# First modulation on TensorE, uneven convolution groups, and a convolution norm merged into its output projection

### What is the reference?

```python
sh1, sc1, g1, sh2, sc2, g2 = jnp.split(silu(c) @ w_mod + b_mod, 6)      # token modulation
csh1, csc1, ... = jnp.split(silu(c_ctx) @ w_mod + b_mod, 6)             # context modulation
hc = modulate(rmsnorm(ctx, norm1_g), csh1, csc1)                        # 256 x 1024
hx = modulate(rmsnorm(x, norm1_g), sh1, sc1)                            # 512 x 1024
q, k, v, u, ga, gc = split(hx @ w_in)                                   # 1024 -> 5632; k and v of hc too

def conformer_conv(u, lw):
    a, b = jnp.split(u, 2, axis=-1)
    g = a * jax.nn.sigmoid(b)
    g = depthwise_conv(g, conv_dw)                                      # 31 taps, 1024 channels
    g = layernorm(g + conv_b, conv_ln_g, conv_ln_b)
    return jax.nn.silu(g) @ w_conv_o
...
merged = sigmoid(ga) * (attend(q, k, v) @ w_attn_o) + sigmoid(gc) * conformer_conv(u, lw)
x = x + g1 * (merged @ w_out)
# then a product-key expert layer, and a second block of two layers with a dense and a routed
# feed-forward; these take over 90% of the time and are not touched
```

### What was edited?

- The 16 modulation slabs come in another layout and are multiplied on TensorE by both conditions at once (two moving columns), into one PSUM bank; VectorE adds the bias straight from there. The conditions come as 16 columns of the small vectors, so the 1 MB of broadcast condition rows is not loaded at the start. The sums of squares go between the slabs.
- The convolution pairs of the projection are followed by 3, 2, 3, 2, 3, 2, 3 and 6 other slabs instead of 3 each.
- The sum over channels that the layernorm's mean needs is built on GpSimd tile by tile during the projection, and TensorE sums it over partitions with one matmul at the end instead of eight.
- The norm has no block of its own: it is at the head of `conv_out`, whose first four slabs start tile by tile, and ScalarE issues the first four modulation row loads before it.

```diff
-CONV_EVERY = 5
 W_IN_OTHERS = list(range(8)) + list(range(28, 44))
-W_IN_ORDER = [8, 9, 10, 11] + [t for c in range(8) for t in [20 + c, 12 + c] + W_IN_OTHERS[3 * c:3 * c + 3]]
+W_IN_BETWEEN = (3, 2, 3, 2, 3, 2, 3, 6)
+W_IN_PARTS = [(c, part, sum(W_IN_BETWEEN[:c]) + part - 2) for c in range(8) for part in range(2 + W_IN_BETWEEN[c])]
+W_IN_ORDER = [8, 9, 10, 11] + [W_IN_OTHERS[other] if part > 1 else 20 + c - 8 * part for c, part, other in W_IN_PARTS]
...
+        mods = self.side[:, 2, 0:2 * MODS]
...
+                act.dma_start(self.vectors[:], d["vectors"]).then_inc(sig("vectors_loaded").sem, 16)
                 act.dma_start(self.x[:], d["x"]).then_inc(arrived.sem, 16)
                 act.dma_start(self.consts[:], d["consts"]).then_inc(loaded.sem, 16)
                 act.dma_start(self.ctx_in[:], d["ctx"]).then_inc(sig("ctx_loaded").sem, 16)
-                act.dma_start(self.vectors[:], d["vectors"]).then_inc(sig("vectors_loaded").sem, 16)
                 act.dma_start(self.small[:], d["small"]).then_inc(sig("small_loaded").sem, 16)
-                act.wait_ge(conded.sem, conded.at(16))
-                for who in range(2):
-                    act.activation(self.crow[:, who, :], self.crow[:, who, :], ACT.Silu).then_inc(ready.sem, 1)
+                act.wait_ge(sig("vectors_loaded").sem, sig("vectors_loaded").at(16))
+                act.activation(s.conds[:], self.vec("conds", 0, 2 * KT), ACT.Silu).then_inc(ready.sem, 1)
                 act.wait_ge(arrived.sem, arrived.at(16))
...
             def _(pe):
-                pe.wait_ge(loaded.sem, loaded.at(16))
-                for n, (src, squares, width) in enumerate(sources):
+                pe.wait_ge(ready.sem, ready.at(1))
+
+                def slab(i):
+                    pe.wait_ge(self.landed[i % SLOTS], 16 * (i // SLOTS + 1))
+                    for k in range(KT):
+                        mm = pe.matmul(mods[:, 2 * i:2 * i + 2], self.wslab(i % SLOTS, k), s.conds[:, 2 * k:2 * k + 2], start=k == 0, stop=k == KT - 1)
+                    mm.then_inc(self.slab_used, 1)
+
+                def square_sum(n):
+                    src, squares, width = sources[n]
                     for k in range(KT):
                         pe.wait_ge(squared.sem, squared.at(KT * n + k + 1))
                         mm = pe.matmul(self.side[:, n, 0:width], self.const("ones"), squares[:, k, 0:width], start=k == 0, stop=k == KT - 1)
                     mm.then_inc(summed.sem, 1)
+                for i in range(MODS):
+                    slab(i)
+                    if i == SLOTS:
+                        pe.wait_ge(loaded.sem, loaded.at(16))
+                        square_sum(0)
+                    elif i == 3 * SLOTS - 1:
+                        square_sum(1)
 
             @block.vector
             def _(dve):
-                def dots(i):
-                    dve.wait_ge(self.landed[i % SLOTS], 16 * (i // SLOTS + 1))
-                    slab, product = self.ring[i % SLOTS][:, 0:D], s.gates[:, 2 * (i % KT):2 * (i % KT) + 2, :].rearrange("p a n -> p (a n)")
-                    if i >= KT:
-                        dve.wait_ge(self.slab_used, i - KT + 1)
-                    dve.tensor_tensor_reduce(product, slab, self.crow[:, 0, :], 1.0, 0.0, ALU.mult, ALU.add, self.mod[:, i, 0:1])
-                    dve.tensor_tensor_reduce(slab, slab, self.crow[:, 1, :], 1.0, 0.0, ALU.mult, ALU.add, self.mod[:, i, 1:2]).then_inc(self.slab_used, 1)
-
...
@@ -576,19 +583,14 @@
                     dve.wait_ge(inverted.sem, inverted.at(n + 1))
                     for k in range(KT):
                         dve.tensor_tensor(squares[:, k, 0:width], src[:, k, 0:width], inverses[n], ALU.mult).then_inc(scaled.sem, 1)
-                dve.wait_ge(ready.sem, ready.at(2))
-                for i in range(MODS - SLOTS):
-                    dots(i)
                 inverse(0)
+                products(0)
                 inverse(1)
-                products(0)
                 products(1)
-                for i in range(MODS - SLOTS, MODS):
-                    dots(i)
                 dve.wait_ge(sig("vectors_loaded").sem, sig("vectors_loaded").at(16))
                 dve.wait_ge(self.slab_used, MODS)
-                dve.tensor_tensor(self.mod[:, 0:MODS, :], self.mod[:, 0:MODS, :], self.vec("b_mod", 0, MODS).unsqueeze(2).to_broadcast([P, MODS, 2]),
-                                  ALU.add).then_inc(self.taken, MODS)
+                dve.tensor_tensor(self.mod[:, 0:MODS, :], mods.rearrange("p (a b) -> p a b", b=2),
+                                  self.vec("b_mod", 0, MODS).unsqueeze(2).to_broadcast([P, MODS, 2]), ALU.add).then_inc(self.taken, MODS)
                 dve.wait_ge(self.taken, MODS)
                 self.gain_of(dve, 0, self.mod[:, KT:MODS, 0], "norm1")
                 self.gain_of(dve, 1, self.mod[:, KT:MODS, 1], "norm1")
...
@@ -629,10 +632,26 @@
                 self.slabs(pe, 0, KV, kv)
                 self.slabs(pe, KV, SLOTS, self.fine(pe, s))
                 self.slabs(pe, KV + SLOTS, N - SLOTS, self.fine(pe, s, SLOTS, ready=None))
+                pe.wait_ge(added.sem, added.at(KT - 1))
+                pe.matmul(self.side[:, 2, :], self.const("ones"), s.sum[:], start=True, stop=True).then_inc(averaged.sem, 1)
 
             @block.gpsimd
             def _(pool):
-                self.split_slabs(pool, s, fine, N)
+                rounded, split = self.sig("slab_rounded"), self.sig("slab_split")
+
+                def add(c):
+                    pool.wait_ge(kept.sem, kept.at(c + 1))
+                    pool.wait_ge(added.sem, added.at(c - 1))
+                    pool.tensor_tensor(s.sum[:], s.sum[:] if c > 1 else s.conv[:, 0, :], s.conv[:, c, :], ALU.add).then_inc(added.sem, 1)
+                for i in range(N):
+                    pool.wait_ge(rounded.sem, rounded.at(i + 1))
+                    pool.tensor_tensor(s.low[:, i % 2, :], self.ring[(fine + i) % SLOTS][:, 0:D], s.high[:, i % 2, :].bitcast(F32),
+                                       ALU.subtract).then_inc(split.sem, 1)
+                    c, part, other = W_IN_PARTS[i]
+                    if part == 1 and c > 2:
+                        add(c - 2)
+                add(KT - 2)
+                add(KT - 1)
 
...
+                    c, part, other = W_IN_PARTS[i]
+                    bank = self.bank[:, i % SLOTS, :]
                     if part < 2:
...
                         keep(c - 1)
                 keep(KT - 1)
 
...
-                    dve.wait_ge(self.taken, fine + CONV_EVERY * c + 2)
+                    dve.wait_ge(self.taken, fine + W_IN_PARTS.index((c, 1, sum(W_IN_BETWEEN[:c]) - 1)) + 1)
...
+    def conv_out(self, s, gain, bias):
...
+        centred, squared, rooted, inverted, scaled, normed = (self.sig(n) for n in ("centred", "squared", "rooted", "inverted", "scaled", "normed"))
+        root, inv, mean = self.stat[:, 0, :], self.stat[:, 1, :], self.side[:, 2, :]
...
             def _(pe):
-                self.slabs(pe, 0, KT, self.linear(pe, self.h))
+                self.norm_pe(pe)
+                for j in range(SLOTS):
+                    pe.wait_ge(self.landed[j], 16 * (base // SLOTS + 1))
+                    pe.wait_ge(self.taken, base + j - SLOTS + 1)
+                    for k in range(KT):
+                        if j == 0:
+                            pe.wait_ge(normed.sem, normed.at(k + 1))
+                        mm = pe.matmul(self.bank[:, j, :], self.wslab(j, k), self.h[:, k, :], start=k == 0, stop=k == KT - 1)
+                    mm.then_inc(self.slab_used, 1)
+                self.slabs(pe, SLOTS, KT - SLOTS, self.linear(pe, self.h))
 
             @block.scalar
             def _(act):
+                for n in range(ROW_SLOTS):
+                    self.fetch_row(act, s, self.d["w_mod"], columns, n)
+                for k in range(KT):
+                    act.wait_ge(centred.sem, centred.at(k + 1))
+                    act.activation(self.squares[:, k, :], s.conv[:, k, :], ACT.Square).then_inc(squared.sem, 1)
+                act.wait_ge(self.sig("summed").sem, self.sig("summed").at(1))
+                act.activation(root, self.side[:, 0, :], ACT.Sqrt, bias=self.eps[EPS], scale=1.0 / D).then_inc(rooted.sem, 1)
+                for k in range(KT):
+                    act.wait_ge(scaled.sem, scaled.at(k + 1))
+                    act.activation(self.h[:, k, :], s.conv[:, k, :], ACT.Silu, scale=gain(k), bias=bias(k)).then_inc(normed.sem, 1)
                 act.wait_ge(second.sem, second.at(32))
                 act.activation(self.crow[:], self.crow[:], ACT.Silu).then_inc(self.sig("cond_ready").sem, 1)
-                for n in range(len(columns)):
+                for n in range(ROW_SLOTS, len(columns)):
                     self.fetch_row(act, s, self.d["w_mod"], columns, n)
 
             @block.vector
             def _(dve):
+                for k in range(KT):
```

(40 more changed lines are left out.)

### What does the profiler show before the change?

The page is one execution under the profiler, slowest core; times in us unless marked ns, Lnnn a source line. Parts: engine busy times, 40 slices in busy tenths (PEclk is TensorE's granted clock), DMA queues, the critical chain, the costliest instruction groups (busy, mean ns, idle before and its releaser), DMA issues. The chain is left out here.

```text
span 4782.4 us, 43840 instructions
## 1 busy us (share of the span) xinstructions
PE 4091.6 (86%) x15066; PEld 2742.5 (57%) x15066; DVE 2880.8 (60%) x4184; ACT 1659.3 (35%) x2193; POOL 1417.4 (30%) x1231
## 2 busy tenths in 40 slices
PE   4988997987776776777979999978999999999995
PEld 3874543432222322323767876767777877778774
DVE  4895656565656656652454456367557475574786
ACT  2322402222212212221324322326445364453675
POOL 0430003666666666664423442310000000000000
PEclk8998998999998998998989999988999999999998
DMA  4225076999999999997212364208658585675895
GB/s 153 94 86 202 1 266 236 376 383 368 364 370 371 370 377 365 365 373 272 84 49 71 96 216 149 88 18 350 260 214 306 190 319 208 227 288 190 326 362 199
DMA packets 260055, 1148.00 MB, mean 240 GB/s; under 512 B 28833, under 2 KB 28833, under 8 KB 212513
## 3 DMA queue, kind: packets, MB, share of 16 engines
q0 software_dynamic: 150768, 549.00, 30.0%
q1 hardware_dynamic: 87216, 514.37, 29.6%
q10 hardware_dynamic: 21888, 82.24, 4.7%
HBM read 1131.33 MB, written 14.16 MB: 240 GB/s over the span
## 5 line engine op out<-in xcount | busy, mean ns | idle before, releaser
L1417 PE MATMUL psum<-row,diag 128*128 128x512 f32 x1632 | 792.4, 632 | 274.0 <-DMA row<-in_peer_v,expert 157.0
L1417 PEld LDWEIGHTS psum<-row,diag 128*128 128x128 f32 x1632 | 312.7, 200 | 741.4 <-issue 451.3
L1248 DVE CUSTOM_DVE_ANT_0 row<-row,psum 128x1024 f32<-128x1024 f32 x412 | 496.9, 1218 | 290.4 <-DMA row<-in_peer_u,expert 250.6
L1215 POOL DMA_INDIRECT row<-in_peer_u,expert x412 | 390.5, 948 | 564.3 <-DVE expert L1161 428.3
L2258 PE MATMUL psum<-exp_high,exp_xt 128*128 128x512 f32 x1320 | 528.1, 400 | 26.2 <-DVE exp_low L2389 19.0
L2258 PE MATMUL psum<-exp_high,exp_xlow 128*128 128x512 f32 x1320 | 518.2, 393 | 0.0
L2258 PE MATMUL psum<-exp_low,exp_xt 128*128 128x512 f32 x1320 | 516.2, 391 | 0.0
L1215 POOL DMA_INDIRECT row<-in_peer_v,expert x408 | 384.9, 943 | 265.3 <-issue 111.2
L1329 ACT ACTIVATE diag<-consts_sb,coef 128x128 f32<-128x128 f32 x512 | 173.6, 392 | 626.7 <-remote 235.3
L2216 POOL COPY exp_number<-moe_slot_token 128x1 uint32 (+1 forms) x15 | 7.8, 521 | 1249.6 <-PE psum L2237 1203.1
L2258 PEld LDWEIGHTS psum<-exp_high,exp_xt 128*128 128x128 f32 x1320 | 249.0, 189 | 81.7 <-DVE exp_low L2389 21.7
(11 more groups left out here) (495 smaller groups left out, 8093.4 us busy)
## 6 DMA issues: line engine op xcount, KB each, us to landing
exp_wring<-in_moe SPq DMA_DIRECT2D x99, 1024.0 KB, 6.5
h<-in_moe SPq DMA_DIRECT2D x66, 1024.0 KB, 6.0
squares<-in_moe SPq DMA_DIRECT2D x66, 1024.0 KB, 6.0
x<-in_moe SPq DMA_DIRECT2D x66, 1024.0 KB, 6.0
slab_ring<-in_moe SPq DMA_DIRECT2D x66, 1024.0 KB, 5.5
slab_ring<-in_w_in SPq DMA_DIRECT2D x92, 512.0 KB
mix_rows<-in_ada ACTq DMA_DIRECT2D x48, 512.0 KB, 5.1
squares<-in_ada ACTq DMA_DIRECT2D x48, 512.0 KB, 6.5
```

What stands on the lines that cost most here:

```text
L1215: pool.indirect_dma_start(out=s.row[row % ROWS], out_offset=None, in_=table, in_offset=bass.IndirectOffsetOnAxis(ap=s.expert[:, g, j:j + 1 ...
L1248: dve.tensor_tensor_reduce(at, at, tokens[g // PH], 1.0, 0.0, ALU.mult, ALU.add, s.act[:, g % 2, j:j + 1]).then_inc(row_used.sem, 1)
L1417: mm = pe.matmul(sums[:, half * T:(half + 1) * T], s.diag[:, (PTOP * g + j) % DIAGS, :], s.row[row % ROWS][:, half * T:(half + 1) * T], st ...
```

### How long did it take before?

| | |
|---|---|
| time, median of 3 runs | 4800.77 us (4797.85 to 4803.23) |
| profiled execution, its own time | 4784.22 us |
| its span | 4782.4 us |
| PE busy | 4091.6 us (86%) |
| DVE busy | 2880.8 us (60%) |
| ACT busy | 1659.3 us (35%) |
| POOL busy | 1417.4 us (30%) |

### What happened to the run time?

Run time stayed within half a per cent, down by 0.16%.

The changed kernel takes 4793.41 us (median of 14 runs, 4784.40 to 4797.96), the kernel before 4799.73 us in the same series (14 runs, 4794.58 to 4806.47). The medians differ by 6.3 us (0.13%); the ratio of the two sets of runs is 0.9984 with a 95% interval of 0.9976 to 0.9991, that is 0.16% or 7.7 us faster. The forecast was 36.5 us. So the stages are compared here, not the spans.

A forecast was written before the change was run, and what follows sets the result against it. The prediction took VectorE to bound the kernel up to the input projection. Gains of 18 + 4.5 + 5.5 + 5.5 + 3 = 36.5 us, nearly all on the path, gave 4764 us, range 4748 to 4779.

The forecast's parts named there:

- Modulation on TensorE: Modulation ahead of the input projection: slabs at most 1.8 us each at full clock, mod ready near 48 us, 18 us gained.
- more at half: Modulation slabs on TensorE: at most 1.8 us each at full clock, more at half clock, with no size given.
- The later stages are unchanged: Stages behind the changed head: claimed unchanged, with no term in the sum of 36.5 us.
- Uneven convolution groups: Input projection: uneven spread of slabs gains only some 4 to 5 us, as VectorE was nearly saturated; counted as 4.5.
- VectorE's 27.1 us for a group: Input projection: one convolution group holds VectorE from 327.88 to 355.00 us, while five TensorE slabs take about as long.
- Norm merged into the output projection: Last tap to output projection: earlier centring and a start with the first normalised tile, 5.5 us gained from each.
- The mean: Norm behind the last tap: one add, copy and matmul bring centring to about 4.5 us behind it, 5.5 us gained.
- The start of the products with the first tile: Output projection: begins with the first normalised tile rather than after all eight, about 5.5 us gained.
- Four rows loaded ahead: Modulation row stage, which ends by its 32 rows: prefetch of four rows gives perhaps 3 us.

### Why was the prediction wrong?

The time was forecast as 4764 us (4748 to 4779) and came out as 4793.41 us, 6.3 us below the 4799.73 us of before. The direction was right, the size not. **Two things made the outcome small: the modulation on TensorE gained nothing, where 18 us had been forecast, and the new position of the code in TensorE's program took 11 us in the routed experts.** Up to attention's first score product the changed kernel gained 16.3 us in the two profiled executions, 19.6 us by the means of three traces of each kind. With 19 unused small products added, which move the code on, it took 4782.19 us, 19.2 us below the 4801.43 us of the kernel before in that series: this is what the change is worth without the loss in the experts, and it still lies outside the forecast range. So the larger miss is the modulation.

**Modulation on TensorE: 18 us forecast, 3.7 us lost.** The forecast took at most 1.8 us for a slab, from products with 128 columns at the full clock (it said "more at half", and had no term for it), and ended with the modulation at 48 us. Its own terms, 12 + 10 + 16 x 1.8, already give 50.8. It was ready at 68.65 us (66.53 before), and the first 16 recorded passes of the input projection then took 6.64 us instead of 5.10, at a granted clock of 0.50 up to 82 and 0.57 up to 85.5 us (before 0.52 up to 80 us and 1.00 from there), so that its second group of products came 3.65 us later; over three traces of each kind it came 4.6 us later. TensorE began sooner than forecast, at 5.95 us, but the 16 slabs took 45.6 us instead of 28.8, the sums of squares 14.8 instead of 10, and slabs that had not landed cost 2.6 us. Slabs took 3.6, 2.7 and 2.2 us in turn. That the work needs fewer engine passes than on VectorE was not what decided: a pass took 0.20 us instead of the reckoned 0.11 wherever the pace was low (30 in 6.00 us from 20 to 26 us, 25 in 5.00 us from 45 to 50 us). At the start of the span the products ran at the low pace; behind the square sums they ran at the high one (45 passes in 5.00 us); and between 35 and 45 us, with nothing but two-column products since the sums, the clock fell again from 1.00 to 0.50 although TensorE never paused. With wide products between them it stayed at 1.00 and a narrow pass took an estimated 0.11 instead of 0.20 us. With the modulation put back on VectorE alone, the kernel took 4788.73 us, 4.7 us less than with it on TensorE; the intervals of the two ratios overlap (0.9970 to 0.9988 and 0.9976 to 0.9991), so no gain is shown, and no net cost either. TensorE, busy all the time by the profile, had the low clock here all the same: 5.00 of 5 us busy from 45 to 50 us, at 0.50. The kernel before had shown it already, in attention's sums with one column (granted clock third from the end):

```profile
457.00:463.00 6.00, 6.00 (x52) 5.96 (x50) 4.23 (x7) 1.74 (x2) 0.00 (x0) 0.93 0.09 36
463.00:471.00 8.00, 8.00 (x39) 8.00 (x38) 0.00 (x0) 0.00 (x0) 0.00 (x0) 0.50 0.00 0
```

TensorE is busy for all 8 us with 39 narrow passes of 0.2 us, at a clock of 0.50 and with no DMA beside it. That row gives an estimate of 0.2 us x 256 passes = 51 us for the modulation, plus 15 us of sums: no gain.

**Code position: 11 us lost.** The longer TensorE program moved the routed experts' loop. In each of its three returns TensorE does one product and then stands still for about 4 us, and the distances between token gathers that span a return grew from 150.3, 151.8 and 151.8 us to 154.6, 154.6 and 155.5 us. With the 19 unused products these stalls vanished. With 45 such products in the kernel before and nothing else, they came up and it took 4811.79 us against 4801.43. That TensorE waits there for code is read from two things. A longer TensorE program alone brought the stalls up and a still longer one removed them; over eight traces, the kernels that stall have 45, 173 or 237 float32 products more ahead of the loop, those that don't have 0 or 192. And the instruction queue moved one packet of 16.4 KB more for every 64 products (111 before, 114 with 192 products more and no stalls), and three packets more wherever there are three stalls (114 with only 45 products more). All stalls follow a jump back in the loop, but three of the eight kernels (before, the inputs alone, 19 products more) make the same jumps without a stall. A border between two packets just behind the first product of a turn would give all of this; that is an argument, and no run measured where the borders lie.

**"The later stages are unchanged"** was the step of the forecast that failed here. Their source is, their place in the program is not. Two other explanations were tried and fell: the new inputs alone left the kernel at 4798.80 us, and starting the changed kernel 18.7 us later made it 19.3 us longer, so that no stage absorbed the shift.

**Uneven convolution groups: 4.5 us forecast, 13.6 us measured** from the second product group of the input projection to the last tap (12.0 by the means of three traces). The forecast held VectorE's 27.1 us for a group fixed. But 2.5 us of that was one multiply of 128x512, and in the changed kernel five of the eight took 0.69 us (median 0.686, before 2.518). From the first multiply to the last tap VectorE's busy time fell from 208.03 to 198.29 us, and its idle time from 13.5 to 9.6 us; the idle time is what the forecast had reckoned with. Some 2 us of the 13.6 only make up for the late start: with the modulation put back on VectorE the products began 2.2 us earlier, and the last tap ended at the same 345.05 us. In the timelines all eleven long ones, eight before and three in the changed kernel, run beside a GpSimd operation that had begun first, as this one of the last group in the kernel before, whose multiply starts at 327.88 us:

```profile
327.44 2.41 POOL L262 TENSOR_TENSOR in_low<-slab_ring,in_high 128x1024 fp32r<-128x1024 f32 x1 [3.40 <-ACT in_high L255]
```

Of the five short ones, four began with no GpSimd operation running, and one 0.02 us behind the start of one (242.31 and 242.29 us), which then took 2.98 us instead of 2.41. That the GpSimd operation sets the length of the multiply is the author's estimate from these lengths; no run took GpSimd's work away.

**Norm merged into the output projection: 11 us forecast, 7.6 us measured** (29.78 to 22.14 us from the last tap to the first product; 8.8 by the means of three traces). The mean came 4.4 us sooner where 5.5 had been forecast: centring starts 5.5 us behind the last tap instead of 9.9. The start of the products with the first tile came about as foreseen (1.9 us behind the first normalised tile instead of 6.4). Not foreseen was that ScalarE issues the four row loads first, from 350.55 to 352.57 us, so that its squares begin 2.0 us behind the centring instead of 0.7.

**Four rows loaded ahead: 3 us forecast, 2.75 us measured** for the whole stretch from the output projection to the last modulation bias; no run took the early loads away, and the same stretch scatters by 2 to 3 us between traces of the same stages.

In total, by the means of three traces: 19.6 us gained at the first score and 11 lost in the experts leave 8.6; measured were 6.3 us by the medians and 7.7 by the ratio. What the gather stage in between adds or takes is not resolved: where it ends, traces of the same stages lie up to 18 us apart (3247.92 and 3266.25 us).

### What carries over to other kernels?

Before narrow products are put on TensorE, look for a stretch of the trace in which it already does such products, and read the granted clock and the passes in it: busy is not the same as fast. When a stage with untouched source gets slower, look for waits on "issue" once per turn of a loop, and move the code by a few harmless instructions in an idle stretch before looking for a cause in the data: here 19 unused products were worth 11 us, more than the change itself. And compare stages, not the spans of two profiled executions, and each stage over several traces: one stretch of the same source differed here by 4 us.

### What did the runs show of the hardware that was not expected?

- At the start of the span the granted clock reads 1.00, but the products run at the low pace up to the wide square sums: 30 passes with two columns took 6.00 us from 20 to 26 us, the same 0.2 us as at 0.50 later, and in the run with wide products between them this lasted to the square sums at 40 us. A reading of 1.00 ahead of the first fall is not to be trusted; the distance of products is.
- A loop's return cost TensorE 4 us or nothing, by the length of the program ahead of it: with 45, 173 or 237 float32 products more it stalled, with 0 or 192 it didn't. Each return that stalled came with one packet more in the instruction queue.
- VectorE's multiply of 128x512 took 2.45 to 2.52 us in all eight groups of the kernel before, and 0.69 us in five of the changed one's eight. All long ones began 0.39 us or more behind the start of a GpSimd operation that was still running; four of the short ones began with none running, one 0.02 us behind the start of one.
